# Forgetting attention with each score computed once by rows, its exponentials kept in SBUF and turned on TensorE, and with high and low halves of the values side by side in one product

**Profile.** One profiled execution on the slowest core, in us unless ns is written; L12 is line 12 of the kernel. 1 busy time (PEld: TensorE's weight loads), 2 busy tenths in 40 slices (PEclk: granted clock), 3 DMA queues, 4 the chain that ended last, 5 costly groups with the idle time before them and its releaser, 6 DMA issues. The chain is left out here.

```text
span 2663.1 us, 36661 instructions
## 1 busy us (share of the span) xinstructions
PE 2303.4 (86%) x11322; PEld 1828.2 (69%) x11322; DVE 1716.6 (64%) x3034; ACT 1580.6 (59%) x2365; POOL 342.8 (13%) x425
## 2 busy tenths in 40 slices
PE   5999999917776999999997999279999999999980
PEld 4888888713444777777775888268888888888860
DVE  4314232135544787888774333579999999999986
ACT  5314342134543888877774433157888888788866
POOL 1101111100001000000000000021222222222221
PEclk9989999957886999999998999589999999999995
DMA  6425453151214222222004433279798878998847
GB/s 218 139 83 165 163 175 118 64 108 54 67 47 124 64 62 64 64 64 64 7 9 141 149 135 128 80 288 371 251 302 261 254 235 292 361 321 261 287 111 271
DMA packets 207042, 427.79 MB, mean 161 GB/s; under 512 B 37992, under 2 KB 84408, under 8 KB 205784
## 3 DMA queue, kind: packets, MB, share of 16 engines
q1 hardware_dynamic: 174872, 323.45, 35.6%
q0 software_dynamic: 32080, 103.20, 13.8%
HBM read 445.05 MB, written 86.39 MB: 200 GB/s over the span
## 5 line engine op out<-in xcount | busy, mean ns | idle before, releaser
L2285 DVE TENSOR_TENSOR moe_w_lo<-fetch_w_raw,moe_w_hi 128x1024 fp32r<-128x1024 f32 x376 | 434.9, 1216 | 8.5 <-ACT moe_w_hi L2214 8.3
L2214 ACT ACTIVATE moe_w_hi<-fetch_w_raw 128x1024 fp32r<-128x1024 f32 x376 | 368.3, 1053 | 67.5 <-PEq L90 36.3
L2339 PE MATMUL moe_ps_gu<-moe_w_hi,moe_xT_hi 128*128 128x512 f32 x736 | 293.1, 398 | 4.3 <-DVE moe_xT_lo L2296 4.3
L2341 PE MATMUL moe_ps_gu<-moe_w_hi,moe_xT_lo 128*128 128x512 f32 x736 | 289.0, 393 | 0.0
L2340 PE MATMUL moe_ps_gu<-moe_w_lo,moe_xT_hi 128*128 128x512 f32 x736 | 288.4, 392 | 0.0
L1260 ACT ACTIVATE fox_p<-fox_ps_t,fox_ncumT 128x512 f32<-128x512 f32 (+4 forms) x352 | 209.6, 595 | 117.7 <-PE fox_ps_t L1434 60.5
L461 PE MATMUL proj_ps_chunk<-proj_hT_hi,proj_w_hi 128*128 128x512 f32 (+1 forms) x576 | 234.6, 407 | 4.7 <-DVE proj_hT_lo L400 2.4
L1344 DVE TENSOR_TENSOR fox_p_lo<-fox_p,fox_p_hi 128x512 fp32r<-128x512 f32 (+4 forms) x352 | 199.2, 571 | 55.1 <-ACT fox_p_hi L1261 54.5
L463 PE MATMUL proj_ps_chunk<-proj_hT_hi,proj_w_lo 128*128 128x512 f32 (+1 forms) x576 | 231.4, 402 | 0.0
L462 PE MATMUL proj_ps_chunk<-proj_hT_lo,proj_w_hi 128*128 128x512 f32 (+1 forms) x576 | 230.9, 401 | 0.0
L1324 DVE CUSTOM_DVE_ANT_0 fox_ps_r<-fox_ps_r,fox_ncum 128x512 f32<-128x512 f32 (+4 forms) x352 | 198.0, 592 | 46.9 <-PE fox_ps_r L1404 25.9
(11 more groups left out here) (318 smaller groups left out, 5138.7 us busy)
## 6 DMA issues: line engine op xcount, KB each, us to landing
fetch_w_raw<-in_w_e_gate_dram SPq DMA_DIRECT2D x192, 512.0 KB
fetch_w_raw<-in_w_e_up_dram SPq DMA_DIRECT2D x192, 512.0 KB
fetch_d_raw<-in_w_e_down_dram SPq DMA_DIRECT2D x92, 1024.0 KB
proj_w_raw<-in_w_in_dram SPq DMA_DIRECT2D x24, 1536.0 KB, 8.0
proj_xt<-in_x_dram SPq DMA_DIRECT2D x16, 512.0 KB
h<-proj_hrow POOLq DMA_DIRECT2D x16, 512.0 KB, 3.2
qT<-proj_qk_out POOLq DMA_DIRECT2D x32, 256.0 KB, 3.3
win_q_raw<-qT SPq DMA_DIRECT2D x32, 256.0 KB, 3.8
```

What stands on the lines that cost most here:

```text
L2214: nc.scalar.activation(w_hi[:, k], w_raw[:, k].rearrange("p j n -> p (j n)"), ACT.Copy).then_inc(gu_high, 1)
L2285: nc.vector.tensor_tensor(w_lo[:, k], w_raw[:, k].rearrange("p j n -> p (j n)"), w_hi[:, k].bitcast(F32), ALU.subtract).then_inc(gu_split, 1)
L2339: nc.tensor.matmul(out, xT_hi[:, slot, k], w_hi[:, k, cols], start=k == 0, stop=False)
L2341: done = nc.tensor.matmul(out, xT_lo[:, slot, k], w_hi[:, k, cols], start=False, stop=k == KT - 1)
```

**Starting point.**

| what | before |
|---|---|
| time, median of 3 runs | 2666.45 us (2666.01 to 2674.58) |
| profiled execution: time / span of the core | 2664.8 us / 2663.1 us |
| busy over the span | PE 2303.4 us (86%), DVE 1716.6 us (64%), ACT 1580.6 us (59%), POOL 342.8 us (13%) |
| mean granted TensorE clock | 0.925 of full speed |
| forgetting attention | from about 826 to about 1420 us of the span |

**Computes.**

```python
def forgetting_attention(q, k, v, log_f, key_valid):
    ...
    cum = jnp.swapaxes(jnp.cumsum(log_f, axis=1), 1, 2)
    ...
    for i in range(lp // Q_BLOCK):
        lo, hi = i * Q_BLOCK, (i + 1) * Q_BLOCK
        s = jnp.einsum('bqhd,bkhd->bhqk', q[:, lo:hi], k[:, :hi]).astype(jnp.float32) * (HEAD_DIM ** -0.5)
        s = s + cum[:, :, lo:hi, None] - cum[:, :, None, :hi]
        mask = (idx[None, :hi] <= idx[lo:hi, None]) & key_valid[None, :hi]
        p = jax.nn.softmax(jnp.where(mask, s, -jnp.inf), axis=-1)
        outs.append(jnp.einsum('bhqk,bkhd->bqhd', p.astype(v.dtype), v[:, :hi]))
```

**Patch.** Each score is computed once, with queries on the partitions. VectorE writes the biased scores of a unit to one of two SBUF tiles `s` and takes the maxima as before; ScalarE takes the exponential in place, a whole row of up to 1,040 keys in one instruction or two halves of a longer row, and its `accum_out` gives the sums. TensorE then turns the exponentials block by block, in transposes of 128 queries each, into the three banks that the second scores had used; ScalarE copies a block to its high half, and VectorE subtracts that from the same PSUM bank for the low half. A bank is free for TensorE when that subtraction is done; before, it was free after the second exponential. The values' high and low halves lie side by side as 128 columns of one operand, so that a block has two products with 128 result rows each where it had three; the two halves of the result are added by a product with `pair_sum` when the output is turned back. The extra rows with the maxima, their transposes and copies, and the masks of the second scores are gone. The 16 meta keys are a block of their own, for all 512 queries. Keys and queries are split in four pieces a head where there were two.

```diff
+def row_pieces(i):
 
     keys = P * (i + 1) + META
...
+    half = keys // 2 // P * P
+    return [(0, keys)] if keys <= 8 * P + META else [(0, half), (half, keys - half)]
...
-        P_SLOTS = 6
-        LAG = 4
-        FIRST = 4 * P + META
+        P_SLOTS = 5
+        LAG = 3
+        PIECES = 4
+        FIRST = SBT + META
...
+            blocks.append((n, TILES, META, 0))
+            blocks += [(n, b, P, P * max(0, b - 4 * g)) for b in range(4 * g + 4)]
...
+        row_at = [[sum(P * (4 * g + i + 1) + META for i in range(j)) for j in range(5)] for g in range(GROUPS4)]
...
-        k_two = m.sb("k_two", [P, 2, TOK], F32R)
-        k_one = m.sb("k_one", [AUG, 2, TOK], F32R)
+        k_hi = m.sb("k_hi", [P, 2, TOK], F32R)
+        k_lo = m.sb("k_lo", [P, 2, TOK], F32R)
         q_two = m.sb("q_two", [P, 2, SEQ], F32R)
-        q_low = m.sb("q_low", [P, 2, SEQ], F32R)
-        v_hi = m.sb("v_hi", [P, 2, BLOCKS, HD + 1], F32R)
-        v_lo = m.sb("v_lo", [P, 2, BLOCKS, HD], F32R)
+        v_two = m.sb("v_two", [P, 2, BLOCKS, 2 * HD], F32R)
...
+        s = [m.sb(f"s{i}", [P, row_at[GROUPS4 - 2 + i][4]]) for i in range(2)]
...
-        top_two = m.sb("top_two", [P, 2, 4, 2], F32R)
-        p = m.sb("p", [P, P_SLOTS, SBT])
...
+                    rate = SPREAD / len(ahead)
+                    events += [(rate * (i + 0.5), "scores", r) for i, r in enumerate(ahead)]
+                    for pair in range(2):
+                        done = sum(len(row_chunks(4 * g + j)) for j in range(2 * pair + 2))
+                        events.append((rate * (done + 0.4), "tops", 2 * (n + 1) + pair))
+                        mine = [r for r in range(pieces_before[n + 1], pieces_before[n + 2]) if pieces[r][1] // 2 == pair]
+                        events += [(rate * (done + 1) + 0.4 * SPREAD * (i + 0.5) / len(mine), "exp", r)
+                                   for i, r in enumerate(mine)]
...
-            def copy_tops(n):
-                h, g = units[n]
-                act.wait_ge(top_turned, n + 1)
-                bank = ps_r[ring_of_tops(n) % R_BANKS]
-                nc.scalar.activation(q_low[HD:AUG, h % 2, g * SBT:(g + 1) * SBT], bank[0:2], ACT.Copy
-                                     ).then_inc(top_ready, 1)
-
...
+            def exponential(r):
+                n, j, c, key, width = pieces[r]
+                g = units[n][1]
+                act.wait_ge(maxed, 2 * n + j // 2 + 1)
+                wait(act, summed, n - GROUPS4 + 1)
+                at = row_at[g][j] + key
+                here = s[g % 2][:, at:at + width]
+                nc.scalar.activation(here, here, ACT.Exp, bias=ntop[:, n % 2, j:j + 1],
+                                     accum_out=part[g][:, j, c:c + 1]).then_inc(probs, 1)
+
+            def probabilities_high(k):
+                n, b, keys, skip = blocks[k]
+                act.wait_ge(p_turned, k + 1)
                 wait(act, pv_done, k + 1 - P_SLOTS)
-                nc.scalar.activation(p[0:keys, slot, 0:width], bank[0:keys, 0:width], ACT.Exp, bias=bias)
-                nc.scalar.activation(p_hi[0:keys, slot, 0:width], bank[0:keys, 0:width], ACT.Exp, bias=bias
-                                     ).then_inc(probs, 1)
+                nc.scalar.activation(p_hi[0:keys, k % P_SLOTS, skip:SBT], ps_t[k % T_BANKS][0:keys, skip:SBT], ACT.Copy
+                                     ).then_inc(p_high, 1)
...
-                bank = ps_r[ring_of_row(r) % R_BANKS][:, 0:width]
-                nc.vector.tensor_tensor_reduce(out=bank, in0=bank, in1=ncum[:, h % 2, key:key + width],
-                                               scale=1.0, scalar=10 * MASK, op0=ALU.add, op1=ALU.max,
-                                               accum_out=mx[g][:, j, c:c + 1]).then_inc(biased, 1)
-
-            def tops(n):
-                h, g = units[n]
-                slot = n % 2
-                dve.wait_ge(biased, rows_before[n + 1])
-                nc.vector.tensor_reduce(ntop[:, slot], mx[g][:], AX.X, ALU.max, negate=True).then_inc(maxed, 1)
-                dve.wait_ge(maxed, n + 1)
-                wait(dve, top_turned, n - 1)
-                nc.vector.tensor_copy(top_two[:, slot, :, 0], ntop[:, slot]).then_inc(top_high, 1)
-                dve.wait_ge(top_high, n + 1)
-                nc.vector.tensor_tensor(top_two[:, slot, :, 1], ntop[:, slot], top_two[:, slot, :, 0].bitcast(F32),
-                                        ALU.subtract).then_inc(top_split, 1)
+                at = row_at[g][j] + key
+                nc.vector.tensor_tensor_reduce(out=s[g % 2][:, at:at + width], in0=ps_r[r % R_BANKS][:, 0:width],
+                                               in1=ncum[:, h % 2, key:key + width], scale=1.0, scalar=10 * MASK,
+                                               op0=ALU.add, op1=ALU.max, accum_out=mx[g][:, j, c:c + 1]).then_inc(biased, 1)
+
+            def tops(which):
+                n, pair = which // 2, which % 2
+                g = units[n][1]
+                js = slice(2 * pair, 2 * pair + 2)
+                dve.wait_ge(biased, rows_before[n] + sum(len(row_chunks(4 * g + j)) for j in range(2 * pair + 2)))
+                nc.vector.tensor_reduce(ntop[:, n % 2, js], mx[g][:, js], AX.X, ALU.max, negate=True).then_inc(maxed, 1)
...
-                nc.vector.tensor_tensor(p_lo[0:keys, slot, 0:width], p[0:keys, slot, 0:width],
-                                        p_hi[0:keys, slot, 0:width].bitcast(F32), ALU.subtract).then_inc(p_split, 1)
+                n, b, keys, skip = blocks[k]
+                dve.wait_ge(p_high, k + 1)
+                nc.vector.tensor_tensor(p_lo[0:keys, k % P_SLOTS, skip:SBT], ps_t[k % T_BANKS][0:keys, skip:SBT],
+                                        p_hi[0:keys, k % P_SLOTS, skip:SBT].bitcast(F32), ALU.subtract).then_inc(p_split, 1)
...
+                nc.vector.tensor_reduce(total[:, n % 2], part[g][:], AX.X, ALU.add).then_inc(summed, 1)
+                dve.wait_ge(summed, n + 1)
+                nc.vector.reciprocal(inv[:, n % 2], total[:, n % 2]).then_inc(inverse, 1)
...
-                nc.tensor.matmul(out[:, 0:width], q_two[:, u, queries], k_two[:, u, keys], start=True, stop=False)
-                done = nc.tensor.matmul(out[:, 0:width], q_low[0:AUG, u, queries], k_one[:, u, keys],
-                                        start=False, stop=not last)
+                nc.tensor.matmul(out, q_two[:, u, queries], k_hi[:, u, keys], start=True, stop=False)
+                done = nc.tensor.matmul(out, q_two[:, u, queries], k_lo[:, u, keys], start=False, stop=not last)
                 if last:
-                    done = nc.tensor.matmul(out[:, width - P:width], ident_r[:], future_r[:, META:DIAG],
+                    done = nc.tensor.matmul(ps_r[r % R_BANKS][:, width - P:width], ident_r[:], future_r[:],
...
-            def turn_tops(n):
-                pe.wait_ge(top_split, n + 1)
-                row_bank_free(ring_of_tops(n))
-                bank = ps_r[ring_of_tops(n) % R_BANKS]
-                for j in range(4):
-                    done = nc.tensor.transpose(bank[0:2, j * P:(j + 1) * P], top_two[:, n % 2, j].bitcast(F32), ident[:])
-                done.then_inc(top_turned, 1)
-
-            def block_scores(k):
-                n, b, keys, skip, width, masked = blocks[k]
+            def turn(k):
+                n, b, keys, skip = blocks[k]
+                g = units[n][1]
+                wait(pe, p_split, k + 1 - T_BANKS)
+                out = ps_t[k % T_BANKS]
+                for j in range(skip // P, 4):
+                    if b == TILES:
+                        pe.wait_ge(probs, pieces_before[n] + sum(len(row_pieces(4 * g + i)) for i in range(j + 1)))
+                    at = row_at[g][j] + (0 if b == TILES else META + b * P)
+                    done = nc.tensor.transpose(out[0:keys, j * P:(j + 1) * P], s[g % 2][:, at:at + keys], ident[:])
+                done.then_inc(p_turned, 1)
...
-                nc.tensor.matmul(out[0:keys, 0:width], k_two[:, u, key], q_two[:, u, queries], start=True, stop=False)
-                if b == 0:
-                    pe.wait_ge(top_ready, n + 1)
-                done = nc.tensor.matmul(out[0:keys, 0:width], k_one[:, u, key], q_low[0:AUG, u, queries],
-                                        start=False, stop=not masked)
-                if masked:
-                    first = META if b == 4 * g else 0
-                    done = nc.tensor.matmul(out[0:keys, 0:masked], ident_r[0:keys, 0:keys],
-                                            later_r[0:keys, first:first + masked], start=False, stop=True)
...
-                nc.tensor.matmul(out[0:HD + 1, skip:SBT], v_hi[0:keys, u, b], high, start=b == 0, stop=False)
-                nc.tensor.matmul(out[0:HD, skip:SBT], v_lo[0:keys, u, b], high, start=False, stop=False)
-                nc.tensor.matmul(out[0:HD + 1, skip:SBT], v_hi[0:keys, u, b], low, start=False, stop=last
```

(114 more changed lines are left out.)

227 lines of the change are left out of this document (70 added, 157 removed).

**Estimate beforehand.** TensorE was taken to bound the attention, 552 of 594 us; relieved to some 460, it would pass the bound to VectorE, about 475, and with about 12% idle the stage takes 550, 44 less: 2622 us, 8 in 10 between 2575 and 2668.

**Outcome.** The edit cost 0.61% of the run time.

The kernel became slower: 2685.66 us, median of 6 runs (2675.99 to 2691.08), against 2666.89 us before. The ratio is 1.0061, with an interval of 1.0041 to 1.0082.

The account below looks back on a forecast made before the run.

Parts of the forecast that it names:

- the sum: Forgetting attention: TensorE falls to some 460 us, VectorE at about 475 becomes the bound, the stage takes about 550, 44 less.
- TensorE bounds the kernel before: Forgetting attention, 594 us: TensorE is the bound, busy for 552 us against 457 for VectorE and 453 for ScalarE.
- its own terms, 51, 10 and 14 us: TensorE in the attention: 51 us from fewer value products, about 10 from transposes replacing second scores, about 14 from maxima's transposes.
- the 22 us of waiting: TensorE's waiting at the transposes of the maxima, 22 us, said to go together with about 14 us of queue.
- The transposes cost about what the second scores had cost: TensorE: second scores, 127 us, and masks, some 18, are replaced by 1,216 transposes, 134 us: about 10 us won.
- ScalarE falls to about 400 us, VectorE has about 475: Attention: ScalarE loses one exponential pass and the maxima's copy, near 400 us; VectorE's low half grows by 10%, about 475.
- The long exponentials: ScalarE in the attention: exponentials read from SBUF, put at 160 to 190 us.
- About 12% of the stage stays idle: Attention: about 12% idle expected, from banks and unit starts, where the bound engine had stood for a fifth before.
- The chain: Start of each unit: last maximum, exponential, transpose, copy and subtraction in sequence, one reason for about 12% idle.
- The banks: Attention: a bank of the turned blocks comes free only after the subtraction, one reason for about 12% idle.
- The way to the other side: Attention: small units can't cover the chain, TensorE's clock falls below 0.96; about 615 us, kernel 2687; slower given 0.15.

**Why the forecast of a gain was wrong.**

The forecast was 2622 us, 44 us faster; the kernel took 2685.66 us, 0.6% slower. The main cause is what happens between two units (a unit is one head and one group of 512 queries), the wait at the handover and above all the fallen clock after it. In the changed kernel the exponentials of the next unit's last rows can only start after its last maximum, and the transposes that open the unit need them. TensorE stands for up to 2.95 us there, some 52 us in all. Its granted clock then falls to 0.50, for some 3 us after the standstill before a unit of the third query group and mostly for about 10 us after the one before the fourth, in which the other two engines wait for it. With useless products put into these standstills, and nothing else changed, the attention took 580.4 us instead of 615.4 and the whole kernel 0.993 of the time before. So 35 us, more than the whole loss, are the clock. With the wait itself taken away, by letting TensorE turn a constant tile instead of the exponentials, the attention took 566.5 us, a further 14 us. Set out from the 597.5 us before: the change without its wait for exponentials wins 31 us, the standstills cost 14, the clock after them costs 35, together 18 us lost.

These totals mix in the half clock, the time with the granted clock at 0.50, that every run has (39 us before, 109 in the changed kernel, 13 with the useless products, 31 with the constant tile). A single head, from the store of its first unit to that of the next head's, tells the same without that mixture: at whole clock it takes 70.4 us in the kernel before, 67.3 with the constant tile and 69.8 with the useless products, and 75.0 in the changed kernel with its fallen clock. So without the wait a head gains 3.0 us, the standstills take 2.4 back, and the clock costs 5.2. At whole clock the change would have been a small gain, not the one forecast.

Two steps failed: the sum took what TensorE is spared as won, and it held no term for the fallen clock after the new standstills, which it named only as an unlikely other way.

Point by point:

1. *TensorE bounds the kernel before, so what it is spared is won.* Mostly wrong for three of a head's four units. It was read from 552 busy microseconds of 594, but a product's recorded time includes its pipeline, which overlaps the next product: starts stood 0.23 us apart at 0.39 us of length, so short gaps hide. The kernel before with one of three value products taken away, nothing else changed but a dearer turning back and the low half of one value column left out, took 1.0006 of the time (0.9989 to 1.0023). Part of that is again the clock, with half clock up from 39 to 93 us. At whole clock it won an estimated 2.7 us of a head for 6 us of TensorE time, nearly all in the unit of the fourth query group, which took 22.55 us instead of 24.83; the third won 0.2 us, though some 2 us of its TensorE work were gone (estimate: a third of its value columns at 0.23 us per 512, less 0.5 us for turning back). In the kernel before VectorE is full over the early part of a head (columns: stretch, length, PE, PEld, DVE, ACT, POOL, clock, DMA, GB/s):

```profile
1160.20:1162.70 2.50, 2.50 (x18) 2.09 (x17) 2.50 (x8) 2.15 (x5) 0.00 (x0) 1.00 0.76 192
1162.70:1165.20 2.50, 2.50 (x16) 1.89 (x15) 2.50 (x8) 2.14 (x5) 0.00 (x0) 1.00 0.97 226
...
1175.20:1177.70 2.50, 1.56 (x12) 0.90 (x10) 2.43 (x8) 1.85 (x4) 0.00 (x0) 1.00 0.11 32
...
1197.70:1200.20 2.50, 2.50 (x17) 1.83 (x17) 1.60 (x3) 2.16 (x5) 0.00 (x0) 1.00 0.00 0
```

   The bound changes within a head: VectorE has 2.4 to 2.5 of 2.5 us while the small units run, and 1.6 inside the large one (the last line), where TensorE's work did count. A busy share over the whole stage hides that.

   The size was off too. The forecast left TensorE some 460 us; its own terms, 51, 10 and 14 us taken from 552, leave 477, as the 22 us of waiting were never busy time, and the turning back became dearer by some 17 us, which had no term. Measured at whole clock, a head has 66.8 us of TensorE before and 60.8 us with the constant tile, 6.0 us less, which is 504 us left of 552.

2. *The transposes cost about what the second scores had cost.* Right. Four transposes of 128 queries are followed by the next product after 0.36 us, and the first product after them takes 0.32 us to the next start instead of 0.23: together 0.45 us for a block, where 0.44 had been forecast.

3. *ScalarE falls to about 400 us, VectorE has about 475.* Near enough: 411 and 459 us measured. The long exponentials, put at 160 to 190 us without a row behind it, took 173.3 us and another 36.7 for reading their sums; the copies, put at what the second exponential had cost, took 187.5 instead of 208 us.

4. *About 12% of the stage stays idle, by the banks and the chain at each unit's start.* The chain was named, but its size was not worked out from the schedule: after the last maximum ScalarE has, before a unit of the fourth group, four pieces of 1.04 to 1.16 us, each with 0.19 us of reading the sum, with the old unit's copies and a piece of the next head's queries (0.62 us) in between, and TensorE nothing but the rest of the old unit's blocks. (475 us with 12% idle are 540 us, too, and not the 550 forecast.) The banks, named beside it, are no cause once the clock is held: with the bank freed one engine earlier the attention took the same 580.4 us, and TensorE waited for the subtraction itself instead. What makes VectorE late with it stays open.

5. *The way to the other side: gaps, a lower clock, 2687 us.* The fallen clock and the time (2685.66 us) came as described, but not quite the place: the small units were to fail to cover the chain, and the standstills were long, 2.3 and 2.95 us, before the two largest units, whose last rows have the longest exponentials, and only 1.0 us before the second group. That the time came within 2 us is in part luck: all 21 us were put on the attention, which grew by 18. What failed was to give this way 0.15 and leave it out of the sum. The trace before already had the clock at 0.64 in the stretch from 1210.20 to 1212.70, after a wait of 1.10 us for the maxima, so the clock fell at times even before a longer standstill was put into each unit.

Doing the next unit's maxima and exponentials earlier is no cure by itself: with them in the first half of a unit, TensorE's wait for exponentials went from 52 to 1.3 us, its wait for VectorE's subtractions from 18.5 to 65.3 us, and the kernel stayed at 1.0055 of before (1.0034 to 1.0077); even at whole clock a head took 72.2 us. A schedule that has both the early exponentials and an even load on VectorE was not tried.

**What to carry to other kernels.**

Before a spared engine is counted as a gain, look at its starts and not at its busy share, and at stretches short enough to show which engine is full in each; then ask what the spared engine will do in the time it is spared. A producer that now hands over a whole unit instead of a block needs its last piece done well before the unit ends, or the consumer stands once in every unit. On TensorE the standstills of two or three microseconds were paid here twice, once as the wait and again, about twice as dear, as half clock after it; products that do nothing, put into a wait that is there anyway, showed that price apart in one run.

**What the hardware showed beside.**

- In the changed kernel the granted clock fell at the waits of 2.31 us (before the third query group, where a wait of 1.43 us had ended 4 us before) and of 2.95 us (before the fourth), and not at those of 1.0 us (before the second). After the wait of 2.95 us that ended at 1268.09 it was whole again between 1276 and 1280, eight to twelve microseconds later. In the kernel before it fell after four of the five waits of 1.1 us before a head's first unit, and not after the fifth (1139.89), nor after those of 0.9 us.
- What half clock costs: with a third of the value products taken out of the kernel before, heads with about 3, 7, 10 and 14 us of it took 69.2, 70.8, 72.4 and 73.9 us, some 0.46 us more for each microsecond. In the kernel before, heads with none took 70.4 us and heads with about 3 us took 71.8 to 72.0.
- The product with float32 operands that is not a transpose is recorded here as two instructions: 128 products with `pair_sum` appear as 256, and the four of a unit take 1.00 us, where the four float32 transposes of the kernel before took 0.41 to 0.47 us. That is some 17 to 19 us more of TensorE over 32 units.
- The first product after a group of float32 transposes is longer than the next one with the same columns: 479 against 395 ns on average over 224, at whole clock.
- A read of ScalarE's sums costs 0.19 us for each of 192 pieces, 36.7 us in all.

```profile
L1352 PE MATMUL fox_ps_o<-fox_p_hi,fox_v_two 128*128 128x512 f32 x224 | 107.2, 479 | 0.0
L1353 PE MATMUL fox_ps_o<-fox_p_lo,fox_v_two 128*128 128x512 f32 x224 | 88.4, 395 | 0.0
```
```profile
L1357 PE MATMUL fox_ps_o<-fox_pair_sum,fox_oT 128*128 128x64 f32 x256 | 35.1, 285 | 0.7 <-ACT fox_oT L1209 0.7
L1196 ACT ACTIVATION_READ_ACCUMULATOR fox_s<-fox_s,fox_ntop 128x1 f32 x192 | 36.7, 191 | 0.0
```

The first fence is of the kernel with useless products, whose clock is whole; the second of the changed kernel.
